# Attention scores over all 128 partitions, with the queries kept twice and the keys' sums added by one product per bank

**Profile.** One profiled execution on the slowest core, in us unless ns is written; L12 is line 12 of the kernel. 1 busy time (PEld: TensorE's weight loads), 2 busy tenths in 40 slices (PEclk: granted clock), 3 DMA queues, 4 the chain that ended last, 5 costly groups with the idle time before them and its releaser, 6 DMA issues.

```text
span 1486.6 us, 14388 instructions
## 1 busy us (share of the span) xinstructions
PE 1238.5 (83%) x4994; PEld 761.3 (51%) x4994; DVE 935.9 (63%) x2028; ACT 397.0 (27%) x1050; POOL 374.0 (25%) x285
## 2 busy tenths in 40 slices
PE   4989999999999999988877377877589877788876
PEld 2876655564777775478544266333474322233322
DVE  5278876974310221165966799798788777767654
ACT  2162111121200322122211223243234333333323
POOL 0000212201000000022433333333347444444530
PEclk9998999999999998998989798788789999989999
DMA  8642444375697665479999999989999999999995
GB/s 355 264 158 92 149 149 170 142 262 226 249 369 299 224 246 186 182 287 424 424 423 426 422 423 421 408 352 423 423 421 421 421 421 422 421 421 421 421 421 243
DMA packets 56089, 484.32 MB, mean 326 GB/s; under 512 B 6480, under 2 KB 8784, under 8 KB 10192
## 3 DMA queue, kind: packets, MB, share of 16 engines
q0 software_dynamic: 36864, 268.45, 43.5%
q1 hardware_dynamic: 18000, 211.35, 36.2%
q10 hardware_dynamic: 1152, 3.59, 0.6%
HBM read 482.32 MB, written 1.05 MB: 325 GB/s over the span
## 4 chain that ended last, share of the span: by engine, by line
PE 49%; DMA 29%; DVE 15%; issue 4%; ACT 2%; POOL 2%; ACTq 0%; DVEq 0%; SPq 0%
PE ps L511 29%; DMA ring<-in_euv,arena 14%; DMA arena<-in_euv,arena 9%; PE ps L599 6%; PE ps L966 5%; PE ps L890 5%; DMA ring<-in_w 3%; DVE xr L1876 3%; PE ps L1099 2%; DVE arena L1852 2%; DVE arena L1425 1%; DMA ring<-in_qkv 1%; DVE arena L1432 1%; DVE ring L1852 1%; POOL arena L2446 1%
## 5 line engine op out<-in xcount | busy, mean ns | idle before, releaser
L2446 POOL DMA_INDIRECT arena<-in_euv,arena x161 | 206.6, 1283 | 593.2 <-DVE arena L1805 308.9
L511 PE MATMUL ps<-arena,ring 128*128 128x128 f32 (+1 forms) x1680 | 243.3, 309 | 31.3 <-DMA ring<-in_qkv 5.8
L511 PEld LDWEIGHTS ps<-arena,ring 128*128 128x128 f32 x1680 | 230.2, 206 | 48.3 <-issue 9.5
L1852 DVE CUSTOM_DVE_ANT_0 arena<-arena 128x1024 f32<-128x1024 f32 x161 | 195.4, 1222 | 71.7 <-DMA arena<-in_euv,arena 67.1
L511 PE MATMUL ps<-arena 128*128 128x128 f32 (+5 forms) x1340 | 198.7, 303 | 31.2 <-ACT arena L1965 21.0
L511 PEld LDWEIGHTS ps<-arena 128*128 128x128 f32 (+1 forms) x1340 | 172.7, 196 | 67.5 <-issue 61.9
L1099 PE MATMUL ps<-arena 128*128 128x512 f32 x356 | 169.2, 620 | 39.9 <-ACT arena L2318 39.9
L2342 ACT ACTIVATE arena<-arena 128x2 f32<-128x2 f32 x127 | 25.7, 202 | 444.3 <-DVE arena L1852 443.7
L1099 PEld LDWEIGHTS ps<-arena 128*128 128x128 f32 x356 | 67.9, 197 | 138.7 <-issue 74.9
L966 PE MATMUL ps<-ring,arena 128*128 128x512 f32 x240 | 115.9, 640 | 25.4 <-DMA ring<-in_w 25.4
L1099 PE MATMUL ps<-ring,arena 128*128 128x512 f32 x216 | 109.6, 652 | 32.2 <-ACT arena L2318 32.1
(11 more groups left out here) (331 smaller groups left out, 1283.8 us busy)
## 6 DMA issues: line engine op xcount, KB each, us to landing
ring<-in_w SPq DMA_DIRECT2D x24, 2048.0 KB, 7.6
ring<-in_ada SPq DMA_DIRECT2D x10, 2048.0 KB, 8.1
ring<-in_qkv SPq DMA_DIRECT2D x9, 2048.0 KB
ring<-in_gates SPq DMA_DIRECT2D x8, 2048.0 KB, 7.7
arena<-in_w SPq DMA_DIRECT2D x6, 2048.0 KB, 10.7
ring<-in_g SPq DMA_DIRECT2D x6, 2048.0 KB
ring<-in_pq SPq DMA_DIRECT2D x6, 2048.0 KB
ring<-in_wp SPq DMA_DIRECT2D x5, 2048.0 KB, 8.2
```

The costliest lines, as they stand in the source:

```text
L511: ins = te.matmul(o, l, r, start=(i == 0), stop=(i == len(pairs) - 1))
L1852: ins = v.tensor_tensor_reduce(out=x, in0=x, in1=xn[:, tt, :], scale=1.0, scalar=0.0, op0=ALU.mult, op1=ALU.add, accum_out=hv[:, n % 16:n ...
L2446: gp.indirect_dma_start(slots[i], None, A["euv"], bass.IndirectOffsetOnAxis(ap=idx[:, n // 16 % 4, e % 16:e % 16 + 1].bitcast(U32), axis=0 ...
```

**Timings so far.**

| what | before |
|---|---|
| median of three runs | 1486.39 us (1484.85 to 1486.86) |
| the profiled execution: its time, its span | 1487.89 us, 1486.6 us |
| busy: TensorE matmul, VectorE, ScalarE, GpSimd | 1238.5, 935.9, 397.0, 374.0 us |
| chain that ended last: TensorE, transfers, VectorE | 49%, 29%, 15% |
| granted TensorE clock, mean | 0.928 |
| transfers, mean over the span | 326 GB/s |
| transfers, 700 to 760 us and 1200 to 1460 us | 422 and 421 GB/s |
| VectorE busy, 900 to 940 us | 38.52 of 40 us |

**Computes.**

```python
def forgetting_attention(q, k, v, log_f):
    c = jnp.cumsum(log_f, axis=-1)
    ...
    s = (jnp.einsum('bhqd,bhkd->bhqk', qi, k).astype(jnp.float32) * scale
         + cq[..., None] - c[:, :, None, :])
    s = jnp.where(kpos[None, :] <= qpos[:, None], s, -jnp.inf)
    p = jax.nn.softmax(s, axis=-1).astype(v.dtype)
```

**Modification.** Queries are kept in two copies of all 128 partitions, with zeros in the half that belongs to the other head: `qT_` for heads 0 to 3, `q_hi` (a part of `xn` that is free then) for heads 4 to 7. For kind 0 VectorE makes both with two masking products behind the rope; for kind 1 ScalarE makes both in two evictions. A score product then contracts all 128 partitions. The products over 8 partitions go; in their place VectorE spreads `c8` over the columns of a bank, masked by head (`key_sums`, 8 partitions by 512), and one matmul of 512 columns over 128 partitions per bank, with a broadcast column of 0 and 1 that picks the bank's heads, opens the bank; rows 8 to 127 of that column are zero. The planned costs of the kind 1 score units of the second half rise from 2 to 3, which shifts the places of all units of the second half among the groups a little.

```diff
@@ -17,7 +17,7 @@
 D = 1024
 RING = 3
 TILE = 4096
-ARENA = 30936
+ARENA = 30920
 N_DIAG = 6
 
 C_MU, C_W0, C_A0, C_KK, C_KA, C_RK, C_CONV, C_SD = 0, 7, 9, 11, 13, 15, 17, 23
@@ -25,7 +25,10 @@
 R_LNXW, R_LNXB, R_SGW, R_SGB, R_BF, N_ROWA = 0, 256, 512, 768, 1024, 1032
 K_ID, K_IU, K_ZN, K_NEG, K_ROT, K_COS, K_SIN, K_IOTA = 0, 128, 256, 384, 512, 640, 896, 1152
 
-K_SU, K_BLK, K_HSEL, K_LEV, N_K = 1168, 1296, 1424, 1426, 2322
+
+K_TURN, K_BANK, K_Q = (1168, 1178), (1172, 1174), 1180
+
+K_SU, K_BLK, K_HSEL, K_LEV, N_K = 1184, 1312, 1440, 1442, 2338
 
 
 SCHEDULE = ["", "", "", "", "", "", "", "d", "ad", "d", "ad", "da", "d", "db", "d", "bd", "b", "d", "bcd", "bcd",
@@ -90,7 +93,7 @@
     yield from ((("x1", 0), 10), (("x1", 1), 7), *ahead[0:0 if tt else 1], (("x1", 2), 4), *ahead[1:1 if tt else 2])
 
     def score(kind):
-        return [(("scores", kind, g), 2) for g in range(2 * tt + 2)] + [(("soft", kind), 6)]
+        return [(("scores", kind, g), 2 + kind * tt) for g in range(2 * tt + 2)] + [(("soft", kind), 6)]
 
     def proj(i, half):
         return ("proj", i, half), 5
@@ -387,7 +390,9 @@
 
         top[0] = base2
         mg, yT = merged[:, 0, :], merged[:, 1, :].rearrange("p (a b) -> p a b", a=8)
+
         qT_ = area(2, 4, 128)
+        q_hi = [xn[:, tt, 512:1024].rearrange("p (a b) -> p a b", a=4) for tt in range(2)]
         fT = qT_
         kT2 = area(2, 4, S)
         vals = area(2, 2, 512)
@@ -1012,16 +1017,18 @@
                     elif g == 0:
                         te.wait_ge(*empty(f"j{tt}.3"))
                         te.wait_ge(*empty(f"j{tt}.4"))
-                        te.wait_ge(*empty(f"cq{tt}"))
+                        te.wait_ge(sig("key_sums"), tt + 1)
                     nk, per = 128 * (tt + 1), 4 // (tt + 1)
                     o = take(f"s{kind}{tt}.{g}", "misc")
+                    if kind:
+
+                        bank = K[:, K_BANK[tt] + g:K_BANK[tt] + g + 1]
+                        te.matmul(o[:], bank.broadcast_to([P, 128]), xn[:, tt, 0:512], start=True, stop=False)
                     for j in range(per):
                         h = per * g + j
                         e, c = h // 4, h % 4
-                        pairs = [(qT_[64 * e:64 * e + 64, kind, c, :], kT2[64 * e:64 * e + 64, kind, c, 0:nk])]
-                        if kind:
-                            pairs.append((ident[0:8, h:h + 1].broadcast_to([8, 128]), c8[0:8, 0:nk]))
-                        ins = mm(o[:, j * nk:(j + 1) * nk], pairs)
+                        ins = te.matmul(o[:, j * nk:(j + 1) * nk], q_hi[tt][:, c, :] if e else qT_[:, kind, c, :],
+                                        kT2[:, kind, c, 0:nk], start=not kind, stop=not kind or j == per - 1)
                     ins.then_inc(*fill(f"s{kind}{tt}.{g}"))
                 elif what == "pt":
                     kind, c = i, half
@@ -1708,7 +1715,15 @@
                             name)
                     done(v.tensor_tensor(d, d, cos, ALU.mult))
                     after()
-                    tell(v.tensor_tensor(d, d, rot_t, ALU.add), "roped")
+                    if i:
+                        tell(v.tensor_tensor(d, d, rot_t, ALU.add), "roped")
+                    else:
+
+                        done(v.tensor_tensor(d, d, rot_t, ALU.add))
+                        after()
+                        done(v.tensor_scalar(q_hi[tt], d, K[:, K_Q + 1:K_Q + 2], None, ALU.mult))
+                        after()
+                        tell(v.tensor_scalar(d, d, K[:, K_Q:K_Q + 1], None, ALU.mult), "roped")
                 elif what == "forget" and i == 0:
                     fx, fe = small[:, 16:24], small[:, 32:40]
                     v.wait_ge(*full(f"fx{tt}"))
@@ -1729,6 +1744,13 @@
                     v.wait_ge(*full(f"cq{tt}"))
                     v.tensor_copy(small[:, 48:56], psum(f"cq{tt}")[:, 0:8])
                     emptied(v.tensor_copy(c8[0:8, here], psum(f"cq{tt}")[0:8, 128:256]), f"cq{tt}")
+                    after()
+
+                    nk, per = 128 * (tt + 1), 4 // (tt + 1)
+                    turn = K[0:8, K_TURN[tt]:K_TURN[tt] + per]
+                    tell(v.tensor_tensor(xn[0:8, tt, 0:512].rearrange("p (j k) -> p j k", j=per),
+                                         c8[0:8, 0:nk].unsqueeze(1).broadcast_to([8, per, nk]),
+                                         turn.unsqueeze(2).broadcast_to([8, per, nk]), ALU.mult), "key_sums")
                 elif what == "scores":
                     kind, g, nk, per = i, half, 128 * (tt + 1), 4 // (tt + 1)
                     name, pe = f"s{kind}{tt}.{g}", pexp[:, per * g:per * g + per, 0:nk]
@@ -2240,7 +2262,11 @@
                     name, kind = f"j{tt}.{i}", i // 3
                     if i in (2, 5):
                         evacuate(name, vals[:, kind, tt, :])
-                    elif i in (0, 3):
+                    elif i == 3:
+                        sc.wait_ge(*full(name))
+                        done(sc.mul(f4(q_hi[tt]), psum(name)[:], K[:, K_Q + 3:K_Q + 4]))
+                        emptied(sc.mul(f4(qT_[:, kind, :, :]), psum(name)[:], K[:, K_Q + 2:K_Q + 3]), name)
+                    elif i == 0:
                         sc.wait_ge(*full(name))
                         emptied(sc.mul(f4(qT_[:, kind, :, :]), psum(name)[:], 0.125), name)
                     else:
@@ -2524,6 +2550,8 @@
     k[:, K_NEG:K_NEG + 128] = np.where(i[None, :] <= i[:, None], 0.0, -1e30)
     k[:, K_BLK:K_BLK + 128] = (i[:, None] // 64) == (i[None, :] // 64)
     k[:, K_HSEL:K_HSEL + 2] = (i[:, None] // 64) == np.arange(2)[None, :]
+    k[:, K_Q:K_Q + 2] = k[:, K_HSEL:K_HSEL + 2]
+    k[:, K_Q + 2:K_Q + 4] = 0.125 * k[:, K_HSEL:K_HSEL + 2]
     d = i % 64
     for m in range(P):
         if d[m] < 8:
@@ -2544,6 +2572,9 @@
         m = (s >> (lv + 1) == t >> (lv + 1)) & ((s >> lv) & 1 == 0) & ((t >> lv) & 1 == 1)
         k[:, K_LEV + lv * 128:K_LEV + (lv + 1) * 128] = m
     k[:, K_IOTA:K_IOTA + 16] = np.arange(16)[None, :]
+    for per, turn, bank in ((4, K_TURN[0], K_BANK[0]), (2, K_TURN[1], K_BANK[1])):
+        k[0:8, turn:turn + per] = i[0:8, None] % per == np.arange(per)[None, :]
+        k[0:8, bank:bank + 8 // per] = i[0:8, None] // per == np.arange(8 // per)[None, :]
     return k
```

**Predicted.** TensorE was taken to bound the first half of the tokens, transfers of expert rows the second. 7.8 + 6.5 - 1 = 13.3 us, from 1486.4 to 1473 us, range 1467 to 1481.

**Effect.** Run time stayed within half a per cent, down by 0.39%.

| | before | after |
|---|---|---|
| median | 1486.39 us (5 runs, 1481.69 to 1486.86) | 1479.31 us (5 runs, 1478.81 to 1481.25) |
| ratio, 95% interval | | 0.9961 (0.9945 to 0.9977) |
| profiled execution: time, span | 1487.89, 1486.6 us | 1478.81, 1477.5 us |
| TensorE matmul busy, VectorE busy | 1238.5, 935.9 us | 1218.8, 939.3 us |
| chain of waits: TensorE, transfers, VectorE | 49%, 29%, 15% | 44%, 27%, 20% |

The ratio is 5.8 us less, 3.4 to 8.2 by the interval; the prediction said 13.4.

The account below looks back on a forecast made before the run.

Parts of the forecast that it names:

- term for the second half: Second half's forget scores: alternation loses 7.5 us of transfer time, of which 6.5 us were counted as regained.
- The cost of alternating heights: First half's forget scores: products over 64 and 8 partitions alternate; without that 8.6 us become 3.6, saving 5.0.
- That half height alone costs nothing: First half, 80 matmuls from 533.3 us, 16 of them over 64 partitions: 0.114 us each, so only alternation costs.
- The clock: First half, gate product behind the forget scores: 6.4 us instead of 3.6; saves 2.8 us if the clock stays up.
- these 7.8 us: First half: 5.0 us from the forget scores plus 2.8 from the clock, all on the chain of waits.
- The added work: Two VectorE maskings, a small product and a second ScalarE eviction per half: 1 us taken off for the second half.

**Why the prediction was half right.**

The main cause of the measured 5.8 us is that TensorE no longer changes the height of its products between neighbouring matmuls in the first half of the tokens, where it sets the pace. With the one wide product per bank alone, the heads' products still over 64 partitions, the kernel was 8.6 us faster than before (5.2 to 12.0); with the full-height products alone, the small products over 8 partitions left between them, it was 3.0 us slower (0.4 to 5.6). The forecast was 13.4 us. The median of 1479.3 us does lie in the stated range of 1467 to 1481, but not by the stated sum, whose term for the second half came to nothing that could be measured.

- **The cost of alternating heights** was read rightly in the forget scores. Those of the first half were forecast to go from 8.6 to 3.6 us and went to 3.5. The price of a change of height comes out of two kernels. With full-height products and small ones over 8 partitions between them, a step takes 0.41 us where two matmuls of 128 columns alone take 0.22, so 0.19 us; in the second half, with 256 columns, 0.63 against 0.43, so 0.20. With the wide product alone, 128 against 64 partitions, four changes take 0.78 us more, 0.19 to 0.20 each. The Trainium skill, in TensorEngine Tiling (Array Packing), section Key Properties, says that changing the tiling mode, and not just the tile, drains TensorE. The traces fit this: products over 64 partitions that follow one another in the same half of the partitions start every 0.112 us, like full ones, and a change of height adds 0.19 to 0.20 us.
- **That half height alone costs nothing** was read from a mean that hides two things. The forecast took it from 80 matmuls of the kernel before, 16 of them rope scores over 64 partitions, at 0.114 us each. The single records of that trace show a change of height on either side of the 16, 0.19 us each: the two steps at the change take 0.205 and 0.213 us instead of 0.112. They also show the products over the upper 64 partitions starting 0.33 us before the last of those over the lower 64 has started, which takes nearly all of it back. The sum did not use the reading.
- **The clock** was read rightly. Before, the granted clock fell to 1.2 GHz during the alternation (a mean of 0.77 of 2.4 GHz from 562 to 570 us, with steps of 0.41 us and then of 0.72), and the gate product behind it took 6.4 us; after, it stays at 2.4 GHz (1.00) and the product takes 3.6. Together with the scores that shortens the chain of waits by 7.9 us in the traces, forecast 7.8.
- **That these 7.8 us reach the end** held in part. With the first half changed alone, the kernel was 4.8 us faster (2.5 to 7.0), so this term of the sum was some 3 us too large; its executions with a mean granted clock of 0.934 to 0.938 ran 4 to 7 us faster than those at 0.921 to 0.931. The term of 7.8 us was read from one execution; the executions that were timed give less of it, and why is open.
- **The second half is where the forecast failed.** It counted 6.5 of the 7.5 us of lost transfer time near 960 us as regained, less 1 us for added VectorE work. The loss went as foreseen: TensorE needs 6.9 instead of 18.4 us there, and the rate near 960 us is the full 423 GB/s. But 4.0 us were lost again near 1070 us, and with the second half changed alone the time was 1.0004 of the kernel before, a gain of 0.9 us at most. The step left out was to ask what the next wait takes once the transfers have caught up. VectorE stands still a hundred microseconds later too, 5.4 us for an output product, and GpSimd issues no gather for 11 us. In the kernel before that pause was covered: at its end 3.3 MB of the gathers already issued were still to be moved. In the changed kernel it was 0.5 MB, and the rate fell to 365 GB/s from 1055 to 1085 us. With half of that output product left out, VectorE's wait fell to 2.1 us, the loss in the changed kernel from 4.0 to 1.5 us, and the time by 3.3 us more; in the kernel before, which has no loss there, the same edit gave 1.2 us, with an interval that includes no gain.
- **The added work**, taken as 1 us, was not measured by itself. In the second half it keeps VectorE busy for 1.7 us (two masking products of 0.49 us, and the spread of the keys' sums, 0.68) and ScalarE for one more eviction of 0.67. In the first half none of it is on the chain of waits, which runs through TensorE there. The kernel without masking and second eviction came out 2.8 us under the changed kernel, which lies within the intervals.

Left open: why the first half's gain is smaller in executions at a lower clock, where the last 2 to 3 us of the second half's gain go that its trace shows and its timing doesn't, and what part the raised planned costs have in the second half.

**What to carry to other kernels.**

Count how often neighbouring matmuls change their contraction height (the number of partitions that they sum over), not how many partitions they use: products of one height follow one another at full pace, and a small helper product between them costs a change on both sides, so gather the helpers into one product per bank. A mean over a group of matmuls can hide such changes; single records show them.

Where transfers set the pace behind a series of waits, a gap that is closed counts only up to the next wait: the backlog that a first gap leaves covers the second. Before counting a gap as regained, look on from it for the next pause in the issue of transfers, and ask whether it was free only because the transfers were late.

**What the hardware showed that was not expected.**

A change of height costs nearly the same whatever the heights (0.19 us between 128 and 8, 0.19 to 0.20 between 128 and 64 partitions, at the full clock) and whatever the columns (0.19 with 128, 0.20 with 256). Products over the lower and the upper 64 partitions overlap: in the kernel before, 16 of them, 8 over each, take 1.64 us from the first start to that of the next full product, where 16 full ones take 1.79, though the 1.64 us include half of the cost of two changes of height. And in stretches of alternating products in which the profile shows TensorE busy throughout, the granted clock still fell: in the kernel with full-height products and small ones between them TensorE is busy for 8.00 of the 8 us from 562 to 570 us, the mean granted clock there is 0.76, and the steps go from 0.41 to 0.72 us.
